# Conditioning rows in four buffers of their own instead of in the weight ring, scaled by ScalarE alone, the sum taken one body later

## The chip, the cores and the metric

The kernel runs on one core of one Trainium2 chip. The metric is device microseconds of one execution. The core has TensorE (matrix products, PE in the profile; PEld is its weight load), VectorE (DVE), ScalarE (ACT), GpSimd (POOL) and SyncE (SP, which only issues transfers). Each engine runs its own instructions in order, and semaphores tie them together.

## The reference

Two transformer blocks run on 256 tokens of width 2048, all in float32. The first block has chunked attention, pooling and a convolutional feed-forward; the second block is conditioned by a vector `c` and has a context of its own, 256 tokens long:

```python
def adaln(cond, w_ada, b_ada):
    return jnp.split(jax.nn.silu(cond) @ w_ada + b_ada, ADA_CHUNKS, axis=-1)   # 6 chunks
...
# first block
    z = rms_norm(x, pre_mix_g) @ w_in;  a = chunked_attention(...);  p = multiscale_pool(...)
    x = x + rms_norm(concat([a, p]) @ w_o, post_mix_g)
    up = causal_dwconv(rms_norm(x, pre_ffn_g) @ w_up, conv_w, conv_b)
    x = x + rms_norm((gelu(up[..., :D_FF]) * up[..., D_FF:]) @ w_down, post_ffn_g)
# second block
    m_lat, m_ctx = adaln(c, w_ada, b_ada), adaln(c_ctx, w_ada, b_ada)
    hc = rms_norm_2(ctx, norm1_g) * (1 + m_ctx[1]) + m_ctx[0]        # keys and values of the context
    h  = rms_norm_2(x, norm1_g) * (1 + m_lat[1]) + m_lat[0]
    ... attention A and B, gates ...
    x = x + m_lat[2] * merge_branches(o_a, o_b, g_a, g_b, w_br_a, w_br_b, w_out)
    h = rms_norm_2(x, norm2_g) * (1 + m_lat[4]) + m_lat[3]
    x = x + m_lat[5] * ((silu(h @ w_ff_gate) * (h @ w_ff_up)) @ w_ff_down)
```

Of the context only `m_ctx[0]` and `m_ctx[1]` are wanted. A modulation chunk is a vector of 2048, a product of one row with a matrix of 2048 rows.

## The kernel before

**Weights.** Every matrix streams from HBM in blocks of 128 partitions x 4 x 256 numbers, 512 KB, through a ring of four slots. SyncE loads block after block into `raw` (`load`, transfer in L434), once the low half of the block four entries earlier is made (semaphore `lo_done`). ScalarE rounds the block to `whi` (`hi`, L615), once TensorE has used up the block four entries earlier (`used`). VectorE takes the rest, `wlo` = `raw` - `whi` (`lo`, L1077). TensorE multiplies each block in 24 products (`multiply`, L1657 to L1661), low half and high half apart, for the precision of float32.

**Stages and bodies.** The work is a list of stages (L148 to L170), each one matrix or a part of it: w_in, w_o, up1_head, up1a, up1c, up1b, down1, up2, down2 of the first block; kv_head, kv, q, gates, branch_a, branch_b, out, glu1_head, glu1a, glu1b, fdown1, glu2, fdown2 of the second. A stage runs as a number of equal bodies, usually of 8 weight blocks (down1 12, down2 20), which make two groups of 256 output columns. The up stages carry the convolution on VectorE and ScalarE, glu the gated product.

**Conditioning.** `w_ada` is cut into 64 items of 256 output columns, 16 for the context and 48 for the tokens. An item is four blocks of 512 KB. The stages with `ada=1` work on one item per body: w_in 7, w_o 4, up1a 5, up1c 1, down1 4, up2 10, down2 2, kv 5, gates 8, branch_a 4, branch_b 2, out 4, glu1a 8. The four blocks lie in the same ring: `ADA_AFTER` puts one each behind the weight blocks 0, 2, 4 and 5 of a body, so that a body of 8 weights has 12 ring entries. ScalarE scales three of them by `silu(c)`, four activations each (L611), into `cond_products`, which lie in the memory of the `whi` slots. VectorE does the third block of the four itself, in `lo`, by multiply-add from `raw`. GpSimd adds up (`condition_body`): per scaled block one add of 512 columns (L475) and one or two of 256 (L479, or L481 and L483), and at the end one of 256 more with VectorE's sum (L488). At the end of the body TensorE sums over the partitions (`take_condition`, L1671, into `ada_sums`), and VectorE adds the bias and stores (`store_mods`, L1211, into `mods`). `mods` is first wanted at three places: VectorE's gain before the context (L1388, ahead of up1c's body), the gain before kv_head (L1434) and the gain before glu1_head (L1591).

**GpSimd's other work** stands in the same queue: the mask for the first attention comes behind the last item of w_in (L498), and keys and queries of the second block are turned in the kv and q stages and at the start of gates.

**Order.** It is written out by hand; there is no planner. Where an entry of the ring belongs to conditioning, the semaphore counts of the next one differ (`hi_done`, `lo_done` and `used` count 2 there).

## Time and profile before

| | |
|---|---|
| median of 3 runs | 2965.1 us (2961.32, 2965.1, 2965.9) |
| the profiled execution | 2970.62 us, its span 2968.8 us |
| TensorE busy | 2859.8 us, 96% of the span; weight load 2609.6 us, 88% |
| VectorE, ScalarE, GpSimd busy | 1887.4 us (64%), 1571.0 us (53%), 784.6 us (26%) |
| bytes moved | 610.72 MB, 206 GB/s in the mean |
| granted TensorE clock | 0.993 in the mean |

Busy time is what the engine spent in instructions; a stretch without it is a wait, and the profile names what ended most of it. The span is the time between the first and the last instruction of the profile. Shares over the whole span average over stages that have different limits, so that the rows further down are cut to single stages. Products overlap in TensorE: their starts, 0.12 us apart in the timeline, show the pace, not their lengths.

### The profile page before, as it was taken

Reading aid. Unit: us, or ns where it says so; the run is one execution under the profiler, and the core shown is the slowest. Engines: PE = TensorE matmul, PEld = TensorE weight load, DVE = VectorE, ACT = ScalarE, POOL = GpSimd, SP = SyncE. Lnnn points to the kernel's source line nnn. Section 1 sums busy time; section 2 is a strip of 40 time slices with the busy share of each in tenths; the row PEclk is TensorE's granted clock in tenths of the full one; section 3 lists DMA queues with packets and bytes.
Section 4 is the critical chain, followed back from the end, with each engine's and each line's share of the span. In section 5 each row is a group of like instructions: output and inputs, shape, how many; then the busy total and the mean of one; then the engine's idle time right before and its main releaser. Section 6 shows DMA issues by size and latency. Waiting matters only on the chain.

```text
span 2968.8 us, 54182 instructions
## 1 busy us (share of the span) xinstructions
PE 2859.8 (96%) x19302; PEld 2609.6 (88%) x19302; DVE 1887.4 (64%) x2292; ACT 1571.0 (53%) x2345; POOL 784.6 (26%) x650
## 2 busy tenths in 40 slices
PE   8998899999999999999999999999889999999999
PEld 8998899998899988888889888889888888888888
DVE  5666677866677776533356656767777665555554
ACT  5555566555566654332344666666656654344443
POOL 2454234303344421111102421234424420000000
PEclk9999999999999999999999999999999999999999
DMA  8874677667777775344556555577767876666665
GB/s 272 270 232 135 205 241 245 209 184 233 243 243 251 248 237 188 100 148 142 160 168 184 187 174 158 187 238 243 235 218 250 267 254 185 185 190 184 186 189 163
DMA packets 174597, 610.72 MB, mean 206 GB/s; under 512 B 19344, under 2 KB 27664, under 8 KB 174096
## 3 DMA queue, kind: packets, MB, share of 16 engines
q1 hardware_dynamic: 162432, 591.47, 63.2%
q10 hardware_dynamic: 10720, 12.51, 1.4%
q0 software_dynamic: 1328, 5.24, 0.5%
q8 instruction: 65, 1.06, 0.1%
q14 instruction: 52, 0.43, 0.0%
HBM read 598.66 MB, written 5.77 MB: 204 GB/s over the span
## 4 chain that ended last, share of the span: by engine, by line
PE 68%; DVE 12%; ACT 8%; DMA 6%; issue 5%; DVEq 1%; ACTq 0%; SPq 0%
PE acc L1657 21%; PE acc L1661 19%; PE acc L1659 8%; PE acc L1660 8%; DVE wlo L1077 4%; DMA raw<-w_ada 3%; ACT whi L615 3%; ACT cond_products L611 2%; DVE conv_out L1171 2%; PE acc L1645 1%; PE acc L1648 1%; PE acc L1647 1%; PE acc L1655 1%; PE sums L1879 1%; DMA raw<-w_fg 1%
## 5 line engine op out<-in xcount | busy, mean ns | idle before, releaser
L1077 DVE TENSOR_TENSOR wlo<-raw,whi 128x1024 fp32r<-128x1024 f32 x864 | 1130.4, 1319 | 857.9 <-ACT whi L615 856.5
L1661 PE MATMUL acc<-operand,wlo 128*128 128x256 f32 (+1 forms) x4816 | 1397.0, 290 | 0.0
L615 ACT ACTIVATE whi<-raw 128x1024 fp32r<-128x1024 f32 x864 | 908.5, 1057 | 912.5 <-PE acc L1661 510.5
L1659 PE MATMUL acc<-operand,whi 128*128 128x256 f32 (+1 forms) x3136 | 936.1, 298 | 65.3 <-DVE wlo L1077 47.3
L1661 PEld LDWEIGHTS acc<-operand,wlo 128*128 128x128 f32 x4816 | 922.5, 192 | 14.3
L1660 PE MATMUL acc<-operand,whi 128*128 128x256 f32 (+1 forms) x3136 | 925.4, 295 | 0.0
L1659 PEld LDWEIGHTS acc<-operand,whi 128*128 128x128 f32 x3136 | 604.4, 193 | 89.5 <-DVE wlo L1077 49.1
L1660 PEld LDWEIGHTS acc<-operand,whi 128*128 128x128 f32 x3136 | 604.8, 193 | 12.4
L1657 PE MATMUL acc<-operand,whi 128*128 128x512 f32 x1680 | 600.0, 400 | 8.5 <-DVE operand L1421 5.9
L475 POOL TENSOR_TENSOR cond_products<-cond_products 128x512 f32<-128x512 f32 x192 | 255.1, 1329 | 1278.0 <-ACT cond_products L611 1277.4
L1657 PE MATMUL acc<-ffn_act,whi 128*128 128x512 f32 x1344 | 474.5, 397 | 3.5 <-DVE wlo L1077 3.5
L611 ACT ACTIVATE cond_products<-raw,cond_silu 128x256 f32<-128x256 f32 x768 | 327.7, 498 | 250.2 <-PE acc L1661 155.6
L1657 PEld LDWEIGHTS acc<-operand,whi 128*128 128x128 f32 x1680 | 316.4, 188 | 84.9 <-issue 6.8
L1661 PE MATMUL acc<-ffn_act,wlo 128*128 128x256 f32 x1344 | 377.0, 281 | 0.0
L1657 PEld LDWEIGHTS acc<-ffn_act,whi 128*128 128x128 f32 x1344 | 252.8, 188 | 63.3 <-DVE wlo L1077 5.3
L1661 PEld LDWEIGHTS acc<-ffn_act,wlo 128*128 128x128 f32 x1344 | 254.6, 189 | 1.0
L483 POOL TENSOR_TENSOR cond_sums<-cond_sums,cond_products 128x256 f32<-128x256 f32 x128 | 165.6, 1294 | 10.0
L1645 PE MATMUL acc<-operand,whi 128*128 128x256 f32 x512 | 160.3, 313 | 0.0
L1648 PE MATMUL acc<-operand,wlo 128*128 128x256 f32 x512 | 145.0, 283 | 0.0
L1647 PE MATMUL acc<-operand,whi 128*128 128x256 f32 x512 | 144.9, 283 | 0.0
L481 POOL TENSOR_TENSOR cond_products<-cond_products 128x256 f32<-128x256 f32 x128 | 132.0, 1031 | 10.0
L1645 PEld LDWEIGHTS acc<-operand,whi 128*128 128x128 f32 x512 | 98.2, 192 | 20.8 <-issue 18.3
(219 smaller groups left out, 2451.3 us busy)
## 6 DMA issues: line engine op xcount, KB each, us to landing
raw<-w_ada SPq DMA_DIRECT2D x256, 512.0 KB, 4.4
raw<-w_in SPq DMA_DIRECT2D x224, 512.0 KB, 4.0
raw<-w_up SPq DMA_DIRECT2D x176, 512.0 KB, 4.5
raw<-w_down SPq DMA_DIRECT2D x88, 512.0 KB, 4.3
raw<-w_fg SPq DMA_DIRECT2D x88, 512.0 KB, 4.3
raw<-w_fu SPq DMA_DIRECT2D x88, 512.0 KB, 4.2
raw<-w_fd SPq DMA_DIRECT2D x88, 512.0 KB, 3.5
raw<-w_o SPq DMA_DIRECT2D x32, 512.0 KB, 4.3
```

What stands on the lines that cost most here:

```text
L475: pool.tensor_tensor(w[:, 0:2, :], w[:, 0:2, :], w[:, 2:4, :], ALU.add).then_inc(ada_ops, 1)
L483: pool.tensor_tensor(CA[:, 1, :], CA[:, 1, :], w[:, 0, :], ALU.add).then_inc(ada_ops, 1)
L611: ins = act.activation(prod[j % RING][:, x, :], raw[j % RING][:, x, :], ACT.Copy, scale=cond_silu(st, u, x))
L615: act.activation(whi[j % RING][:], raw[j % RING][:], ACT.Copy).then_inc(hi_done, 2 if st.entries[j % st.upb - 1] == (None, ADA_VEC) else 1)
L1077: dve.tensor_tensor(wlo[j % RING][:], raw[j % RING][:], whi[j % RING][:].bitcast(F32), ALU.subtract).then_inc(lo_done, 2 if prev[0] is Non ...
L1645: pe.matmul(half, h[:, x, f], mov[:, 0], start=first and m == 0, stop=False, skip_group_check=True)
L1647: pe.matmul(half, h[:, x, f], mov[:, 1], start=False, stop=False, skip_group_check=True)
L1648: ins = pe.matmul(half, l[:, x, f], mov[:, 0], start=False, stop=last, skip_group_check=True)
L1657: pe.matmul(both, h[:, x, f], mov, start=first, stop=False)
L1659: pe.matmul(out_, h[:, x, f], mov[:, 0], start=first, stop=False)
L1660: pe.matmul(out_, h[:, x, f], mov[:, 1], start=False, stop=False)
L1661: ins = pe.matmul(out_, l[:, x, f], mov[:, 0], start=False, stop=last)
```

## The change

Conditioning leaves the ring. It gets four slots `cond_rows` of 256 KB; an item is now eight halves of 256 KB. SyncE loads them behind the weight blocks that `SP_AT` names, counted from the body's start, so that those for counts of 8 and more fall into the next body (`late`); before that it waits until GpSimd has added up what lay in the slot (`SLOT_FREE`). ScalarE scales every half in place, two activations behind each of the eight high halves of a body. GpSimd adds half to half in `cond_pair`, 512 columns each, seven times, and then the two parts to `cond_sums`. TensorE takes the sum in the next body, behind its fourth block (`TAKE_AT`), VectorE stores behind its seventh low half (`STORE_AT`). The last item of out is taken behind the sums of squares (`flush`), those of the stages ahead of kv_head and gates in kv_head and q. The steps of VectorE and ScalarE that were placed by ring entry have new numbers for the body of 8 entries. On the host `w_ada` is laid out as 64 items (those of the context twice) behind 2 KiB of padding; a partition's row has 1 MiB + 2 KiB, before 768 KiB. The memory for the new buffers comes from a smaller scratch area.

```diff
-ADA_VEC = 2
-ADA_AFTER = (0, 2, 4, 5)
-ADA_ADDS = {0: 2, 1: 5, 3: 8}
-ADA_OPS = 9
+COND_SLOTS = 4
+COND_HALVES = 8
+COND_OPS = 8
+SP_AT = {5: (0,), 6: (1,), 7: (2,), 8: (3,), 10: (4, 5), 11: (6,), 12: (7,)}
+SLOT_FREE = (4, 5, 6, 7, 9, 9, 10, 11)
+TAKE_AT, STORE_AT = 3, 6
...
-            if ada and j in ADA_AFTER:
-                self.cond.append(len(self.entries))
-                self.entries.append((None, ADA_AFTER.index(j)))
         self.upb = len(self.entries)
+        self.late = {j - self.upb: h for j, h in SP_AT.items() if j >= self.upb} if ada else {}
+        self.flush = bool(ada) and kind == "out"
...
+    def half_of(n, half):
+        items = w_ada[:, 2 * GW:].rearrange("p (n k c) -> p n k c", k=KT, c=GW)
+        return items[:, ds(n, 1), 2 * half:2 * half + 2, :].rearrange("p g k c -> p (g k) c")
...
-        prod = [sb(f"cond_products{i}", [P, UK, GW], F32, 16512 + (RING + i) * unit_b) for i in range(RING)]
+        cond = [sb(f"cond_rows{i}", [P, 2, GW], F32, here(2 * GW * 4)) for i in range(COND_SLOTS)]
...
-        CA = sb("cond_sums", [P, 2, GW], F32, here(2 * GW * 4))
+        CP = sb("cond_pair", [P, 2, GW], F32, here(2 * GW * 4))
+        CA = sb("cond_sums", [P, GW], F32, here(GW * 4))
...
+            def cond_load(n, h):
+                sp.wait_ge(ada_ops, n * COND_OPS + SLOT_FREE[h])
+                sp.dma_start(cond[h % COND_SLOTS][:], half_of(n, h)).then_inc(cond_in[h % COND_SLOTS], 16)
+            def load(st, b, late):
                 for j, (gb, u) in enumerate(st.entries):
-                    if gb is None:
-                        src = block_of("ada", b + (st.ib - (ADA_CTX if st.ib >= ADA_CTX else 0)), UK * u)
-                    else:
-                        src = st.src(b, st.GB, gb, u)
-                    before = prior[j] if j < RING else st.entries[j - RING]
-                    if before[0] is None and before[1] != ADA_VEC:
-                        sp.wait_ge(hi_done, unit(st, b, j) - (RING - 1))
-                    else:
-                        sp.wait_ge(lo_done, unit(st, b, j) + 1)
+                    sp.wait_ge(lo_done, unit(st, b, j) + 1)
                     if st is st_inh and j in (0, 2):
                         first_rows(j // 2)
-                    sp.dma_start(raw[j % RING][:], src).then_inc(raw_in[j % RING], 16)
+                    sp.dma_start(raw[j % RING][:], st.src(b, st.GB, gb, u)).then_inc(raw_in[j % RING], 16)
                     if st is st_inh and j == RING - 1:
                         first_rows(2)
                         first_rows(3)
-            mark = lambda entries: [e[0] is None for e in entries]
-            prior = [(0, 0)] * RING
+                    for h in late.get(j, ()):
+                        cond_load(b + (st.ib - 1), h)
+                    if st.ada:
+                        for h in SP_AT.get(j, ()):
...
+                            cond_load(b + st.ib, h)
...
-                for i, u in enumerate(ADA_ADDS):
-                    j = st.cond[u]
-                    w = prod[j % RING]
-                    at = n * ADA_OPS + (0, *ADA_ADDS.values())[i]
-                    pool.wait_ge(hi_done, unit(st, b, j) + 1)
-                    pool.wait_ge(ada_ops, at + 1)
-                    pool.tensor_tensor(w[:, 0:2, :], w[:, 0:2, :], w[:, 2:4, :], ALU.add).then_inc(ada_ops, 1)
...
-                    if u == 0:
-                        pool.wait_ge(ada_red, n + 1)
-                        pool.tensor_tensor(CA[:, 1, :], w[:, 0, :], w[:, 1, :], ALU.add).then_inc(ada_ops, 1)
-                    else:
-                        pool.tensor_tensor(w[:, 0, :], w[:, 0, :], w[:, 1, :], ALU.add).then_inc(ada_ops, 1)
-                        pool.wait_ge(ada_ops, at + 3)
-                        pool.tensor_tensor(CA[:, 1, :], CA[:, 1, :], w[:, 0, :], ALU.add).then_inc(ada_ops, 1)
...
+                done = n * COND_OPS + COND_OPS
+                for h in range(1, COND_HALVES):
+                    pool.wait_ge(cond_made, n * COND_HALVES + (h + 1))
+                    pool.wait_ge(ada_ops, done + (h - 1))
+                    pool.tensor_tensor(CP[:], cond[0][:] if h == 1 else CP[:], cond[h % COND_SLOTS][:],
+                                       ALU.add).then_inc(ada_ops, 1)
+                    if between is not None and h in (1, 3, 5):
+                        between(h // 2)
+                pool.wait_ge(ada_ops, done + (COND_HALVES - 1))
+                pool.wait_ge(ada_red, n + 1)
+                pool.tensor_tensor(CA[:], CP[:, 0, :], CP[:, 1, :], ALU.add).then_inc(ada_ops, 1)
...
-            def hi(st, b, j, before=(0, 0), item=None):
-                gb, u = st.entries[j % st.upb]
-                if gb is None and u == ADA_VEC:
-                    return
+            def hi(st, b, j):
                 act.wait_ge(raw_in[j % RING], filled(st, b, j))
-                if before[0] is not None:
-                    act.wait_ge(used, unit(st, b, j) + 1)
-                elif before[1] != ADA_VEC:
-                    act.wait_ge(ada_ops, item * ADA_OPS + (ADA_ADDS[before[1]] + 1))
-                else:
-                    act.wait_ge(used, unit(st, b, j) + (1 - RING))
-                if gb is None:
-                    for x in range(UK):
-                        ins = act.activation(prod[j % RING][:, x, :], raw[j % RING][:, x, :], ACT.Copy,
-                                             scale=cond_silu(st, u, x))
-                    ins.then_inc(hi_done, 1)
-                    return
-                act.activation(whi[j % RING][:], raw[j % RING][:], ACT.Copy).then_inc(
-                    hi_done, 2 if st.entries[j % st.upb - 1] == (None, ADA_VEC) else 1)
+                act.wait_ge(used, unit(st, b, j) + 1)
+                act.activation(whi[j % RING][:], raw[j % RING][:], ACT.Copy).then_inc(hi_done, 1)
+            def condition(st, b, h):
+                n = b + st.ib
+                rows = cond[h % COND_SLOTS]
+                act.wait_ge(cond_in[h % COND_SLOTS], n * 32 + (h // COND_SLOTS + 1) * 16)
+                for x in range(2):
+                    ins = act.activation(rows[:, x, :], rows[:, x, :], ACT.Copy, scale=cond_silu(st, h, x))
+                ins.then_inc(cond_made, 1)
...
-                        hi(st, b, j, before, b + st.ib)
+                        hi(st, b, j)
                     elif st.next is not None:
-                        hi(st.next, 0, j - st.upb, before, b + st.ib)
-                    if st is st_dn1 and j == RING + 10:
+                        hi(st.next, 0, j - st.upb)
+                    if st.ada and j - RING < COND_HALVES:
+                        condition(st, b, j - RING)
...
-                    if u == ADA_VEC:
-                        n = b + (st.ib + j // st.upb)
-                        dve.wait_ge(raw_in[j % RING], filled(st, b, j))
-                        dve.wait_ge(ada_red, n + 1)
-                        for x in range(UK):
-                            w, c = raw[j % RING][:, x, :], cond_silu(st, u, x)
-                            if x:
-                                dve.wait_ge(ada_sum, n * (UK - 1) + x)
-                                ins = dve.scalar_tensor_tensor(out=CA[:, 0, :], in0=w, scalar=c, in1=CA[:, 0, :],
-                                                               op0=ALU.mult, op1=ALU.add)
-                            else:
-                                ins = dve.tensor_scalar(CA[:, 0, :], w, c, None, ALU.mult)
-                            ins.then_inc(lo_done if x == UK - 1 else ada_sum, 1)
...
+                    if owed and j - RING == STORE_AT:
+                        store_mods(b + (st.ib - 1))
...
-                if st.ada:
-                    store_mods(st, b)
+                if st.flush and final:
+                    store_mods(b + st.ib)
...
-                pe.wait_ge(ada_ops, n * ADA_OPS + (ADA_OPS + 1))
+                    ins.then_inc(used, 1)
+            def take_condition(n):
+                pe.wait_ge(ada_ops, n * COND_OPS + 2 * COND_OPS)
...
+                    if owed and j == TAKE_AT:
+                        take_condition(b + (st.ib - 1))
...
             sum_squares(6)
+            take_condition(st_u1a.ib - 1)
             body(st_u1h, 0)
...
-        "w_ada": by_block(a["w_ada_2"][0]), "w_in2": by_block(a["w_in_2"][0]), "w_bra": by_block(a["w_br_a_2"][0]),
+        "w_ada": np.concatenate([ada[:, 0, :2], ada[:, :ADA_CTX].reshape(P, -1, GW), ada.reshape(P, -1, GW)], axis=1).reshape(P, -1), "w_in2": by_block(a["w_in_2"][0]), "w_bra": by_block(a["w_br_a_2"][0]),
...
-    nc = bacc.Bacc("TRN2", target_bir_lowering=False, num_devices=1)
+    nc = bacc.Bacc("TRN2", target_bir_lowering=False, num_devices=1, dynamic_dma_scratch_size=4096)
```

SyncE, start of the first body of up2; `raw` are the ring's slots, `w_up` is its weight and `w_ada` conditioning. Before:

```order
L434 DMA raw0_49<-w_up 128x1024
L434 DMA raw1_50<-w_ada 128x1024
L434 DMA raw2_51<-w_up 128x1024
L434 DMA raw3_52<-w_up 128x1024
L434 DMA raw0_49<-w_ada 128x1024
L434 DMA raw1_50<-w_up 128x1024
L434 DMA raw2_51<-w_up 128x1024
L434 DMA raw3_52<-w_ada 128x1024
```

Now (L442 is the weight's transfer, L434 that of a half; `cond_rows3` at the second row is the last half of the stage before):

```order
L442 DMA raw0_49<-w_up 128x1024
L434 DMA cond_rows3_64<-w_ada 128x512
L442 DMA raw1_50<-w_up 128x1024
L442 DMA raw2_51<-w_up 128x1024
L442 DMA raw3_52<-w_up 128x1024
L442 DMA raw0_49<-w_up 128x1024
L442 DMA raw1_50<-w_up 128x1024
L434 DMA cond_rows0_61<-w_ada 128x512
L442 DMA raw2_51<-w_up 128x1024
L434 DMA cond_rows1_62<-w_ada 128x512
```

The slot of a weight block no longer changes with conditioning: four weight blocks lie in the four slots, and the halves have moved behind them.

ScalarE, part of a body of up2; `conv_out` is the convolution's step on ScalarE, `gate_act` its activation. Before:

```order
L615 ACTIVATE whi0_53<-raw0_49 128x1024
L611 ACTIVATE cond_products1_62<-raw1_50,cond_silu_78 128x256 x4
L671 ACTIVATE conv_out_71<-conv_in_70,vectors_76 128x256 x2
L615 ACTIVATE whi2_55<-raw2_51 128x1024
L615 ACTIVATE whi3_56<-raw3_52 128x1024
L623 ACTIVATE gate_act_72<-conv_out_71 128x512
```

Now:

```order
L600 ACTIVATE whi0_53<-raw0_49 128x1024
L608 ACTIVATE cond_rows0_61<-cond_rows0_61,cond_silu_79 128x256 x2
L600 ACTIVATE whi1_54<-raw1_50 128x1024
L608 ACTIVATE cond_rows1_62<-cond_rows1_62,cond_silu_79 128x256 x2
L600 ACTIVATE whi2_55<-raw2_51 128x1024
L608 ACTIVATE cond_rows2_63<-cond_rows2_63,cond_silu_79 128x256 x2
L600 ACTIVATE whi3_56<-raw3_52 128x1024
L608 ACTIVATE cond_rows3_64<-cond_rows3_64,cond_silu_79 128x256 x2
```

Three scalings of four activations have become eight of two, one behind every high half.

TensorE, from the end of out to the first block of glu1_head; `ada_sums` is the sum of an item over the partitions, `sums` the sums of squares, `acc` the products. Before:

```order
L1661 MATMUL acc<-operand,wlo_60 128x256
L1668 ISA
L1669 REGISTER_ALU
L1671 MATMUL ada_sums<-ident_ones,cond_sums 128x1 x2
L1694 REGISTER_ALU
L1694 COMPARE_AND_BRANCH
L1702 MATMUL sums<-rstd,ident_ones 128x256
L1705 MATMUL sums<-conv_out,ident_ones 128x256 x2
L1657 MATMUL acc<-operand,whi_53 128x512
```

Now:

```order
L1642 MATMUL acc<-operand,wlo_60 128x256
L1672 REGISTER_ALU
L1672 COMPARE_AND_BRANCH
L1680 MATMUL sums<-rstd,ident_ones 128x256
L1683 MATMUL sums<-conv_out,ident_ones 128x256 x2
L1651 MATMUL ada_sums<-ident_ones,cond_sums 128x1 x2
L1638 MATMUL acc<-operand,whi_53 128x512
```

The last item's sum has moved from the end of the loop's body to a place behind the sums of squares, and stands directly ahead of the next stage's products.

## Rows read from the trace of the kernel before

**Rows 1.** The windows of whole stages; times in us, instruction counts in brackets
```profile
core 0: us, PE busy (x) PEld busy (x) DVE busy (x) ACT busy (x) POOL busy (x), PEclk, DMA share, GB/s
560.00:650.00 90.00, 90.00 (x751) 89.94 (x750) 64.17 (x85) 43.33 (x51) 0.00 (x0) 1.00 0.64 192
820.00:1054.00 234.00, 219.65 (x1792) 215.53 (x1791) 187.59 (x240) 144.53 (x229) 98.08 (x83) 1.00 0.75 246
1640.00:1930.00 290.00, 279.45 (x2080) 246.36 (x2079) 191.77 (x319) 186.16 (x361) 80.77 (x68) 0.99 0.54 173
1945.00:2048.00 103.00, 95.92 (x755) 95.48 (x754) 68.89 (x71) 63.82 (x98) 42.70 (x34) 0.94 0.70 224
2060.00:2100.00 40.00, 34.21 (x279) 33.40 (x279) 30.60 (x35) 20.74 (x30) 16.59 (x14) 1.00 0.71 223
2112.00:2196.00 84.00, 80.64 (x667) 79.83 (x666) 63.58 (x75) 49.08 (x75) 39.97 (x33) 1.00 0.79 258
2245.00:2420.00 175.00, 172.84 (x988) 149.44 (x987) 124.90 (x136) 110.66 (x171) 88.03 (x68) 1.00 0.81 267
```

**Rows 2.** The list of waits of TensorE: total us, times, longest us
```profile
PE acc L1659 <- DVE wlo L1077: 47.3, 49, 8.7
```

**Rows 3.** The chain of waits in up2: start us, us, what
```profile
938.09 1.69 DVE wlo L1077
939.93 3.45 DMA raw<-w_ada
943.41 1.71 ACT cond_products L611 x4
```

**Rows 4.** The timeline of TensorE and VectorE in up2: start us, us, what
```profile
886.68 0.15 DVE L1211 TENSOR_TENSOR mods<-ada_sums,vectors 128x2 f32 x1
890.02 0.28 PE L1659 MATMUL acc<-operand,whi 128*128 128x256 f32 x1
890.14 0.28 PE L1660 MATMUL acc<-operand,whi 128*128 128x256 f32 x1
903.74 0.50 PE L1671 MATMUL ada_sums<-ident_ones,cond_sums 128*128 128x1 f32 x4
912.20 0.15 DVE L1211 TENSOR_TENSOR mods<-ada_sums,vectors 128x2 f32 x1
```

**Rows 5.** The groups of instructions on GpSimd by form
```profile
L475 POOL TENSOR_TENSOR cond_products<-cond_products 128x512 f32<-128x512 f32 x192 | 255.1, 1329 | 1278.0 <-ACT cond_products L611 1277.4 <-POOL tiles L528 0.4
L488 POOL TENSOR_TENSOR cond_sums<-cond_sums 128x256 f32<-128x256 f32 x64 | 78.0, 1218 | 5.0
```

**Rows 6.** The DMA issues of the page
```profile
raw<-w_ada SPq DMA_DIRECT2D x256, 512.0 KB, 4.4
tiles<-gates_spilled ACTq DMA_DIRECT2D x8, 256.0 KB, 4.3
```

**Rows 7.** The DMA queues of the page: packets, MB, share of 16 engines
```profile
q1 hardware_dynamic: 162432, 591.47, 63.2%
q10 hardware_dynamic: 10720, 12.51, 1.4%
```

**Rows 8.** The timeline at the end of w_in
```profile
201.26 0.52 POOL L498 MEMSET operand_scratch<- 64x512 f32 x1
205.33 1.06 ACT L615 ACTIVATE whi<-raw 128x1024 fp32r<-128x1024 f32 x1 [0.92 <-DMA raw<-w_o]
206.44 1.06 PE L1732 MATMUL turned<-ident_ones,tiles 128*128 128x128 f32 x8 [0.95 <-issue]
```

**Rows 9.** The timeline at the end of out
```profile
2205.36 1.04 ACT L615 ACTIVATE whi<-raw 128x1024 fp32r<-128x1024 f32 x1
2206.43 1.23 DVE L1077 TENSOR_TENSOR wlo<-raw,whi 128x1024 fp32r<-128x1024 f32 x1 [1.70 <-ACT whi L615]
2207.97 1.75 DVE L1288 RECIPROCAL rstd<-rstd 128x256 f32<-128x256 f32 x1
```

More of the change, by code:

```diff
@@ L81, in __init__ @@
         self.bodies = groups // per_body
-        self.entries, self.last, self.cond = [], [], []
+        self.entries, self.last = [], []
         self.across = across
@@ L122, in number @@
         n += st.ada * st.bodies
-    for st, after in zip(stages, stages[1:] + [None]):
-        st.next = after
+    for st, prior, after in zip(stages, [None] + stages[:-1], stages[1:] + [None]):
+        st.prior, st.next = prior, after
     assert n == ADA_ITEMS
@@ L238, in build @@
         astep = sem("astep")
+        cond_in = [sem(f"cond_in{i}") for i in range(COND_SLOTS)]
+        cond_made = sem("cond_made")
         ada_ops = sem("ada_ops")
-        ada_sum = sem("ada_sum")
         ada_red = sem("ada_red")
@@ L437, in load @@
                         first_rows(3)
-            mark = lambda entries: [e[0] is None for e in entries]
-            prior = [(0, 0)] * RING
-            for st in stages:
-                own = st.entries[-RING:]
-                first = mark(prior) != mark(own)
-                if first:
-                    load(st, 0, prior)
-                if st.bodies > int(first):
-                    with sp.Fori(int(first), st.bodies) as b:
-                        load(st, b, own)
-                prior = own
+                    for h in late.get(j, ()):
[3 more added lines that the diff above has]
+                            cond_load(b + st.ib, h)
+            for st in stages:
+                owed = st.prior.late if st.prior is not None else {}
+                peel = owed != st.late
+                if peel:
+                    load(st, 0, owed)
+                if st.bodies > int(peel):
+                    with sp.Fori(int(peel), st.bodies) as b:
+                        load(st, b, st.late)
             for n, (k0, k1) in enumerate(((0, 8), (8, 12), (12, 14), (14, KT))):
@@ L677, in body @@
                 for j in range(RING, RING + st.upb):
-                    before = st.entries[j - RING]
                     closing = final and st.kind in SUMMED and j - RING == st.last[-1]
@@ L1552, in _ @@
                 for j in range(RING, RING + st_g.upb):
-                    second = st_g.entries[j - RING][0] is not None and AT_B <= s + 1 < AT_B + NB_
+                    second = AT_B <= s + 1 < AT_B + NB_
                     if second:
@@ L1559, in _ @@
                         lo(st_ba, 0, j - st_g.upb)
[L1560 to L1561 removed]
+                    if b and j - RING == STORE_AT:
+                        store_mods(b + (st_g.ib - 1))
                     norms(NQ + s)
@@ L1684, in body, with run @@
                         sum_squares(insert)
-                if st.ada:
-                    take_condition(st, b)
-            def run(st, insert=None):
-                if insert is not None:
-                    body(st, 0, insert=insert)
-                    with pe.Fori(1, st.bodies) as b:
-                        body(st, b, fresh=False)
-                else:
-                    with pe.Fori(0, st.bodies) as b:
-                        body(st, b)
+                    if owed and j == TAKE_AT:
+                        take_condition(b + (st.ib - 1))
+            def run(st):
+                held = bool(st.ada)
+                peel = int(owes(st) != held)
+                if peel:
+                    body(st, 0, owed=owes(st))
+                with pe.Fori(peel, st.bodies) as b:
+                    body(st, b, owed=held)
             def sum_squares(i):
@@ L1784, in _ @@
             body(st_up1c, 0)
-            with pe.Fori(0, st_up1b.bodies - 1) as b:
-                body(st_up1b, b)
-            body(st_up1b, st_up1b.bodies - 1, insert=3)
+            body(st_up1b, 0)
+            with pe.Fori(1, st_up1b.bodies - 1) as b:
+                body(st_up1b, b, owed=False)
+            body(st_up1b, st_up1b.bodies - 1, insert=3, owed=False)
             run(st_dn1)
```

113 lines of the change are left out of this document (52 added, 61 removed).

## The prediction

> **What bounds the kernel now.** The page's busy shares come first: TensorE is busy for 96% of the span, so a change that touches no matrix product can win only in the rest and in the products that run slowly just after a wait. Then I cut the span into stages [rows 1]. In a stage without conditioning (560 to 650) TensorE is idle for 0.00 us, although VectorE and ScalarE do the same convolution work there as in the stage at 820 to 1054, which has conditioning and leaves TensorE idle for 234.00 - 219.65 = 14.35 us. The two differ in the ring. The list of waits names the low half of a weight block as what TensorE waits for, 49 times and 47.3 us, 8.7 of them at the start [rows 2].
>
> The chain of waits shows why [rows 3]: VectorE ends a low half, that frees a raw slot, the transfer of a conditioning block into it takes 3.45 us, and only then does ScalarE scale it. With four of twelve entries of a body belonging to conditioning, the four slots hold about three weight blocks, and the delay reaches TensorE.
>
> How long a body should be: products start every 0.12 us (890.02, 890.14); 8 blocks of 24 products make 23.04 us, and the small sum into ada_sums takes 0.50 us: 23.54 us [rows 4]. How long it is: one pair of modulations is stored per body, at 886.68 and 912.20, so 25.52 us [rows 4].
>
> **The change, part by part.**
>
> *The ring carries weights alone.* This is the gain. Convolution stages with conditioning (up1a, up1c, up2) have 5 + 1 + 10 = 16 bodies; 25.52 - 23.54 = 1.98 us each, 31.7 us. In branch_a TensorE is idle for 103.00 - 95.92 = 7.08 us, and the granted clock is 0.94, which means that 12% of the stretch ran at 1.2 GHz instead of 2.4 and lost 0.06 x 103 = 6.2 us behind these waits: 13.3 us, of which I take 12, since the root and reciprocal work at its start stays. Idle in branch_b is 5.79, in out 3.36, in glu1a 2.16 [rows 1]. In the gates stage 10.55 us are idle, but the attention's own steps cause most of it; between 0 and 10 I take 3. Sum: 31.7 + 12 + 5.8 + 3.4 + 2.2 + 3 = 58.1 us. The kv stage and down1 are full already and I count nothing there.
>
> *ScalarE scales eight halves instead of three blocks.* Four scalings take 1.71 us [rows 3], so a half of two takes 0.86 and eight take 6.9 us where 5.1 were spent. In the convolution stage ScalarE is busy for 144.53 of 234 us, 15.8 us per body; it becomes 17.5 of 23.5. That is hidden behind TensorE as long as its waits do not add up to more than 6 us per body: rival 1. VectorE loses its four multiply-adds, which costs and gains nothing on the path.
>
> *GpSimd* did three wide adds and six narrow ones per item; now it does seven wide ones at 1.33 and one narrow one at 1.22 [rows 5], 10.5 us inside a body of 23.5. Off the path except at two places below.
>
> *Transfers.* The bytes stay. A half of 256 KB may land as early as in proportion to its size, 2.2 us, or as late as another 256 KB read, 4.3, while a 512 KB block takes 4.4 [rows 6]; I take 4.3. SyncE issues it behind a weight block, once the low half four units earlier is made. ScalarE scales it behind the block's high half two or three units later. For seven halves that leaves 7.3 us, for the fifth 4.4: two units of 2.88, less 2.4 for high and low half, plus 1.06 for the next high half. So the fifth may hold ScalarE for some tenths, which the ring's lead of three units covers; without that lead it would be up to 1 us in each of 64 bodies. What stands behind a half in SyncE's queue is the next weight block. A half waits for GpSimd's add on the slot, and every such add follows a scaling that stands, in ScalarE's order, at least one high half before the low half for which SyncE waits anyway. So I cost this wait at nothing; rival 3 is the case that it isn't.
>
> Does a packet cost by its bytes or by its number? Halves have 2 KB per partition, blocks 4 KB. Queue q10 spent 1.4% of 16 engines on 10720 packets of 1167 bytes, 62 ns each, and q1 63.2% on 162432 of 3641 bytes, 185 ns [rows 7]: 53 and 51 ns per KB, so bytes decide, and I cost the split at nothing (bounds: 0, and a half as dear as a block, which is rival 2). On the layout, the row of w_ada grows from 768 KiB to 1 MiB + 2 KiB. The Trainium skill, "DMA: Bandwidth & Descriptors", section "Latency and other measured facts", tells of row pitches at large powers of two that slow copies from HBM (207 GB/s at 512 KiB, 164 at 2 MiB) and are mended by 4 KiB of padding, not by 192 bytes. The 2 KiB here lie between, no run shows them, and by that rule, were the padding too small, some of rival 2's chance would be due to it.
>
> *The sum is taken a body later.* TensorE's 0.50 us merely move. But at two ends of stages the last item is now late, since its last half is scaled behind the high half that TensorE's last block releases. (a) From w_in to the first attention TensorE waits for GpSimd's mask, which stands behind the last add. Before, the mask was done at 201.26 and the turn of tiles began at 206.44. Now: high half until 206.39, half 0.86, add 1.33, last add 1.22, mask 0.52 make 210.3, and 0.2 for the handover: 4.1 us later [rows 5, 8]. (b) From out to glu1_head the last modulation must be stored before the gain. High half until 2206.40, half 0.86, adds 1.33 and 1.22, TensorE 0.50, store and gain 0.4 make 2210.7, where the reciprocal began at 2207.97 [rows 9]: 2.7 us. At the ends of out and w_o ScalarE's root, too, stands behind one half more, 0.86; in out the store is later still, and in w_o I take 0 (up to 0.9). Together 6.8 us (bounds 4 and 9).
>
> **Sum.** -58.1 + 6.8 = -51.3 us. The profiled execution took 2970.6 us, 1.8 beyond its span, and would take 2919.3. The three runs shown have their median at 2965.1, and 2965.1 - 51.3 = 2913.8; I say 2913.
>
> **Rivals.**
>
> 1. *ScalarE becomes the pace of the convolution bodies.* For it: its order is fixed, it gains 1.8 us of work per body, eight new waits stand in front of high halves, and its waits for VectorE's steps stay. Were each half to hold it for some 0.9 us, a body would take 17.5 + 7.2 = 24.7 us or more. Against: a half lands before it is wanted, except the fifth, and the same order ran without idle time at 560 to 650. Price: the 16 bodies win 0.6 to 0.8 instead of 1.98, 20 us less: 2934.
>
> 2. *The transfers become the bound, and the kernel slower.* In glu1a the queues are busy for 0.81 of a body of some 23.5 us with 12 blocks [rows 1], 1.59 us per block. If a half cost as much as a block, 16 of them would need 25.4 us per body, 1.86 more than the forecast's 23.54. There are 45 eight-block bodies outside kv and gates (w_in 7, w_o 4, up 16, branch_a 4, branch_b 2, out 4, glu1a 8): 2913 + 84 = 2997. It decides from the point where a half costs over (23.5 - 12.7) / 8 = 1.35 us of the queues; by bytes it costs 0.80. Against it stand the two queues' times per KB, and glu1a itself, where 267 GB/s leave TensorE idle for no more than 2.16 us.
>
> 3. *SyncE is held by GpSimd,* that is, the ring isn't freed but tied to the adds by another wait. For it: GpSimd also turns keys and queries in front of the gates' conditioning, and a weight block stands behind each half. Against: TensorE's demand comes 3.5 us later than the earliest possible issue. Price: 3 us in each of the gates' 8 bodies, 24 us, with the 3 us of gain there lost: 2940.
>
> **Chances.** Forecast 0.68, rival 1 0.15, rival 2 0.10, rival 3 0.07. The forecast's own range: its low end is 2913, less 7.5 if all the idle time of the gates goes too, less 3 for smaller handovers, less up to 10 for the slow first products behind the other waits, which I did not count apart: 2892; its other end, with a fifth of the gain missing, is 2924. Rivals 1 and 3 end below 2950, also where both come in part, and below 2892 I leave 10 us for what the rows don't show of starts of stages. So 2882 to 2950 should hold the time eight times in ten. Runs of this kernel agree within about 0.2%, 6 us: below that no change can be told. Faster 0.87 (forecast, most of rivals 1 and 3), same 0.04, slower 0.09.
>
> **What would show it.** In the profile after: stored modulations 23.4 to 23.8 us apart in up2; TensorE's idle time there and in branch_b below a quarter of now, its clock 1.00 in branch_a; ScalarE waiting for cond_rows transfers only at fifth halves; the first turn of tiles 4 us behind the last product of w_in and the mask just before it. It would be wrong if SyncE's list of waits named GpSimd with more than some microseconds, if landing of w_ada halves rose over 5 us, or if TensorE still waited for low halves as often as now.

## The result and the profile after

The changed kernel takes 2950.1 us (median of 4 runs, 2946.81 to 2953.86), the kernel before 2965.5 in the same series: a ratio of 0.9944, 95% interval 0.9929 to 0.9959. It is faster, by 15 us; 52 were forecast, and 2950.14 lies just outside the range (2882 to 2950). The profiled execution took 2953.86 us. The page of the profile after begins (busy us, share of the span, instructions):

```profile
span 2952.1 us, 54312 instructions
PE 2854.9 (97%) x19302; PEld 2618.3 (89%) x19302; DVE 1797.3 (61%) x2036; ACT 1661.8 (56%) x2601; POOL 823.1 (28%) x586
```

Where the time went is read stage by stage. TensorE's products with low halves are all in the traces, 8 per weight block, so that counting them gives the last product of each stage. The lengths between those moments, in us (stages that moved by less than 1 us left out; the last column is an experiment told below):

| stage | before | after | forecast of the move | moved | halves one block earlier |
|---|---|---|---|---|---|
| w_in and w_o | 307.7 | 308.0 | +4.1 | +0.3 | 308.0 |
| up1a, up1c, up2 (16 bodies) | 408.7 | 406.2 | -31.7 | -2.5 | 377.0 |
| up1b, down1, down2 | 373.1 | 377.3 | 0 | +4.2 | 370.5 |
| gates | 318.6 | 309.7 | -3 | -8.9 | 309.2 |
| branch_a | 109.1 | 111.9 | -12 | +2.8 | 111.2 |
| branch_b | 53.8 | 47.0 | -5.8 | -6.8 | 47.0 |
| out | 98.9 | 93.9 | -3.4 | -5.0 | 93.9 |
| glu1_head | 33.3 | 36.4 | +2.7 | +3.1 | 36.4 |
| glu1a | 187.2 | 181.9 | -2.2 | -5.3 | 181.7 |

Two terms failed, the convolution bodies by 29.2 us and branch_a by 14.8; the other gains were 11.6 us larger than forecast, which hides a part of it. In the third row of the table, up1b takes 124.6 us instead of 118.5, down1 3.6 less and down2 1.7 more. At the start of up1b TensorE waits once for 7.1 us (2.2 before) for a low half, behind steps of the convolution and a gain on VectorE; the forecast had counted nothing there. The windows after, over the stages of [rows 1] (the first is part of up2, and the third of branch_a):

```profile
core 0: us, PE busy (x) PEld busy (x) DVE busy (x) ACT busy (x) POOL busy (x), PEclk, DMA share, GB/s
850.00:1010.00 160.00, 147.90 (x1203) 147.31 (x1202) 123.64 (x134) 104.75 (x180) 76.03 (x50) 0.98 0.71 238
1640.00:1920.00 280.00, 275.95 (x2071) 244.34 (x2071) 180.61 (x290) 193.99 (x385) 89.19 (x62) 1.00 0.57 179
1940.00:2030.00 90.00, 82.52 (x632) 82.00 (x632) 57.66 (x48) 57.34 (x92) 36.20 (x26) 0.91 0.69 219
2045.00:2085.00 40.00, 40.00 (x337) 40.00 (x336) 29.10 (x31) 27.95 (x44) 21.48 (x14) 1.00 0.83 257
2095.00:2178.00 83.00, 83.00 (x695) 83.00 (x695) 59.44 (x61) 58.58 (x95) 40.29 (x29) 1.00 0.83 268
2225.00:2400.00 175.00, 174.71 (x1014) 153.20 (x1013) 105.49 (x109) 126.99 (x207) 82.38 (x59) 1.00 0.86 276
```

In branch_b, out and glu1a TensorE has no idle time left, or 0.29 us. In up2 it is idle for 160 - 147.9 = 12.1 us (9.3 before in the same window). The list of waits of the same stretch of up2 names the holder:

```profile
ACT cond_rows L608 <- DMA cond_rows<-w_ada: 54.7, 21, 4.8
PE acc L1640 <- DVE wlo L1053: 12.1, 6, 2.6
```

ScalarE is busy for 104.75 us and waits 54.7 for halves, together 159.5 of 160: it sets the pace of these bodies. The chain of waits shows one turn of it (start us, us, what):

```profile
917.52 1.22 DVE wlo L1053
...
918.90 0.33 SPq L442
...
919.48 6.81 DMA cond_rows<-w_ada
...
926.73 0.29 ACT cond_rows L608
...
927.13 1.04 ACT whi L600
```

This is the chain of [rows 3] again, with another slot in it. VectorE ends a low half, SyncE may go on, a half of conditioning takes 6.81 us, and ScalarE, which serves its queue in order, makes the next high half only behind it; the next low half waits for that. Why the half is issued so late shows in the timeline of the same body:

```profile
908.04 3.21 DVE L1146 SCALAR_TENSOR_TENSOR conv_out<-conv_in,vectors,conv_out 128x256 f32<-128x256 f32 x4
908.86 0.33 SPq L434 DMA_DIRECT2D cond_rows<-w_ada  x1
914.15 4.58 DVE L1053 TENSOR_TENSOR wlo<-raw,whi 128x1024 fp32r<-128x1024 f32 x3
915.55 0.33 SPq L442 DMA_DIRECT2D raw<-w_up  x1
916.19 0.33 SPq L434 DMA_DIRECT2D cond_rows<-w_ada  x1
919.48 0.85 SPq L434 DMA_DIRECT2D cond_rows<-w_ada  x2
919.74 0.91 ACT L608 ACTIVATE cond_rows<-cond_rows,cond_silu 128x256 f32<-128x256 f32 x2 [4.43 <-DMA cond_rows<-w_ada]
926.31 0.91 ACT L608 ACTIVATE cond_rows<-cond_rows,cond_silu 128x256 f32<-128x256 f32 x2 [3.73 <-DMA cond_rows<-w_ada]
```

From 908.04 to 914.15 VectorE works off the convolution and makes no low half. SyncE issues nothing between 908.86 and 915.55, then four weight blocks and four halves within 6 us. The half with the 6.81 us is the fifth, one of the two issued at 919.48; the one with the wait of 4.43 us is the fourth, issued at 916.19. If ScalarE's scalings are numbered by half, the fourth and fifth halves hold it in up2 for 38.5 us (9 waits) and 32.9 us (10), the other six for 14.4 together.

### The profile page after: what moved, and what is told of

It reads as the page before. It is cut to its first block, busy times and chain, and to the rows that moved or that the text cites. A ratio compares the mean times of both kernels' runs of the same rounds, so it can differ in the third digit from the quotient of the medians.

```text
span 2952.1 us, 54312 instructions
## 1 busy us (share of the span) xinstructions
PE 2854.9 (97%) x19302; PEld 2618.3 (89%) x19302; DVE 1797.3 (61%) x2036; ACT 1661.8 (56%) x2601; POOL 823.1 (28%) x586
## 4 chain that ended last, share of the span: by engine, by line
PE 76%; DVE 8%; ACT 6%; DMA 5%; issue 5%; SPq 0%; DVEq 0%; ACTq 0%; POOL 0%; POOLq 0%
PE acc L1638 20%; PE acc L1642 20%; PE acc L1640 10%; PE acc L1641 10%; DMA cond_rows<-w_ada 5%; ACT whi L600 2%; DVE wlo L1053 2%; PE acc L1626 2%; ACT cond_rows L608 2%; PE acc L1629 2%; PE acc L1628 2%; PE acc L1636 1%; PE sums L1861 1%; DVE conv_out L1146 1%; PE acc L1869 1%
## 5 line engine op out<-in xcount | busy, mean ns | idle before, releaser
L1053 DVE TENSOR_TENSOR wlo<-raw,whi 128x1024 fp32r<-128x1024 f32 x864 | 1113.3, 1296 | 955.1 <-ACT whi L600 953.4
L483 POOL TENSOR_TENSOR cond_pair<-cond_pair,cond_rows 128x512 f32<-128x512 f32 x384 | 593.0, 1544 | 754.5 <-ACT cond_rows L608 753.3
L1640 PEld LDWEIGHTS acc<-operand,whi 128*128 128x128 f32 x3136 | 609.4, 194 | 71.8 <-issue 37.8
L1641 PEld LDWEIGHTS acc<-operand,whi 128*128 128x128 f32 x3136 | 609.6, 194 | 12.5
L608 ACT ACTIVATE cond_rows<-cond_rows,cond_silu 128x256 f32<-128x256 f32 x1024 | 459.6, 496 | 191.8 <-DMA cond_rows<-w_ada 190.0
L1638 PEld LDWEIGHTS acc<-operand,whi 128*128 128x128 f32 x1680 | 316.3, 188 | 78.6 <-issue 5.8
L483 POOL TENSOR_TENSOR cond_pair<-cond_rows,cond_rows 128x512 f32<-128x512 f32 x64 | 92.1, 1438 | 639.3 <-ACT cond_rows L608 639.3
L1626 PEld LDWEIGHTS acc<-operand,whi 128*128 128x128 f32 x512 | 97.7, 191 | 20.0 <-issue 19.3
L1628 PEld LDWEIGHTS acc<-operand,whi 128*128 128x128 f32 x512 | 97.9, 191 | 7.9 <-issue 7.9
```

Source lines behind the costliest of these rows:

```text
L483: pool.tensor_tensor(CP[:], cond[0][:] if h == 1 else CP[:], cond[h % COND_SLOTS][:], ALU.add).then_inc(ada_ops, 1)
L608: ins = act.activation(rows[:, x, :], rows[:, x, :], ACT.Copy, scale=cond_silu(st, h, x))
L1053: dve.tensor_tensor(wlo[j % RING][:], raw[j % RING][:], whi[j % RING][:].bitcast(F32), ALU.subtract).then_inc(lo_done, 1)
L1626: pe.matmul(half, h[:, x, f], mov[:, 0], start=first and m == 0, stop=False, skip_group_check=True)
L1628: pe.matmul(half, h[:, x, f], mov[:, 1], start=False, stop=False, skip_group_check=True)
L1638: pe.matmul(both, h[:, x, f], mov, start=first, stop=False)
```

## The experiments

The main theory, L: a half of conditioning is issued behind a low half that VectorE's convolution makes late, and ScalarE stands at it. Its rivals: T, the transfers are too slow; S, ScalarE has too much work; G, GpSimd's adds slow VectorE; P, the pitch of w_ada's rows slows the halves. Theory B is about branch_a. All ratios are to the kernel before in the same series.

**Halves one block earlier.**

```diff
-SP_AT = {5: (0,), 6: (1,), 7: (2,), 8: (3,), 10: (4, 5), 11: (6,), 12: (7,)}
+SP_AT = {4: (0,), 5: (1,), 6: (2,), 7: (3,), 9: (4, 5), 10: (6,), 11: (7,)}
```

> All halves are issued one weight block earlier (half 0 behind block 4, ... the fifth and sixth behind block 9). Theory L (a half is issued behind a low half that VectorE's convolution makes late, and ScalarE then stands at it): up1a, up1c and up2 fall from some 26 to 23.5 to 24.3 us per body, the whole by 25 to 35 us to about 2920. Theory T (the halves' transfers themselves are too slow for the queue): an earlier issue only lengthens the landing, within 5 us of 2950. Theories G (GpSimd's adds slow VectorE) and S (ScalarE has too much work): within 5 us of 2950.

Measured: 2915.0 us, 0.9819 (0.9803 to 0.9835). The window of up2:

```profile
850.00:1010.00 160.00, 160.00 (x1338) 160.00 (x1337) 143.04 (x153) 120.87 (x200) 83.84 (x55) 1.00 0.83 272
```

TensorE is idle for 0.00 us, and the 16 bodies give 31.7 us against before, 408.7 - 377.0, which is the forecast's term. Two stores in a row of the modulations, of the changed kernel and of this one:

```profile
879.56 0.15 DVE L1185 TENSOR_TENSOR mods<-ada_sums,vectors 128x2 f32 x1
905.80 0.15 DVE L1185 TENSOR_TENSOR mods<-ada_sums,vectors 128x2 f32 x1
```

```profile
884.54 0.15 DVE L1185 TENSOR_TENSOR mods<-ada_sums,vectors 128x2 f32 x1
908.01 0.15 DVE L1185 TENSOR_TENSOR mods<-ada_sums,vectors 128x2 f32 x1
```

26.24 us a body in the one, 23.47 in the other; over all ten bodies of up2 it is 25.6 and 23.5. The halves' median landing is the same in both, 4.4 us (4.9 in the window of up2): the transfers are no faster, they only start in time. Theory T falls, theory L stands.

**No transfers of halves.**

```diff
-                    for h in late.get(j, ()):
-                        cond_load(b + (st.ib - 1), h)
-                    if st.ada:
-                        for h in SP_AT.get(j, ()):
-                            cond_load(b + st.ib, h)
+                    if st is st_in and isinstance(b, int) and j == 5:
+                        for h in range(COND_SLOTS):
+                            cond_load(0, h)
...
-                act.wait_ge(cond_in[h % COND_SLOTS], n * 32 + (h // COND_SLOTS + 1) * 16)
+                act.wait_ge(in_ones, 16)
+                act.wait_ge(cond_in[h % COND_SLOTS], 16)
+                act.wait_ge(ada_ops, n * COND_OPS + SLOT_FREE[h])
...
-                    ins = act.activation(rows[:, x, :], rows[:, x, :], ACT.Copy, scale=cond_silu(st, h, x))
+                    ins = act.activation(rows[:, x, :], IO[:], ACT.Copy, scale=cond_silu(st, h, x))
```

> No half is loaded but the first four; ScalarE scales a constant tile of the same size instead, with the same eight scalings, and GpSimd adds as before: the transfers of w_ada and ScalarE's wait for them are left out, no other work. Theories L and T: the 16 convolution bodies run in 23.5 us, 35 to 42 us less than 2950, about 2912. Theories G and S: those bodies stay at 25 to 26 us, and the whole falls by less than 10 us.

Measured: 2915.4 us, 0.9816 (0.9800 to 0.9832), the bodies 23.5 us. Removing the transfers gains what issuing them earlier gains. ScalarE's eight scalings alone, theory S, hold nobody up.

**Small adds on GpSimd.**

```diff
-                    pool.tensor_tensor(CP[:], cond[0][:] if h == 1 else CP[:], cond[h % COND_SLOTS][:],
-                                       ALU.add).then_inc(ada_ops, 1)
+                    c = slice(0, GW if h == 1 else 8)
+                    pool.tensor_tensor(CP[:, :, c], (cond[0] if h == 1 else CP)[:, :, c],
+                                       cond[h % COND_SLOTS][:, :, c], ALU.add).then_inc(ada_ops, 1)
```

> Six of GpSimd's seven wide adds per item cover 8 columns instead of 256 in each part, so that GpSimd hardly works beside VectorE; most of the sum is left out. Theory G (the adds slow VectorE's steps, and these pace the convolution bodies): the 16 bodies fall by 1 to 2 us each, 16 to 32 us in all. Theories L, T and S: within 6 us of 2950.

Measured: 2910.7 us, 0.9810 (0.9794 to 0.9827). Against theory L's expectation, this opens the convolution bodies too: the 16 take 377.0 us. (Some 10 us more come from branch_a, below.) The groups of VectorE's low halves and convolution steps in up2 from 850 to 1010, first with the halves one block earlier and full adds, then with small adds (count, busy us, mean ns):

```profile
L1053 DVE TENSOR_TENSOR wlo<-raw,whi 128x1024 fp32r<-128x1024 f32 x55 | 89.1, 1637 | 8.8 <-ACT whi L600 8.6
L1146 DVE SCALAR_TENSOR_TENSOR conv_out<-conv_in,vectors,conv_out 128x256 f32<-128x256 f32 x56 | 36.2, 705 | 4.7 <-ACT conv_out L664 4.7
```

```profile
L1054 DVE TENSOR_TENSOR wlo<-raw,whi 128x1024 fp32r<-128x1024 f32 x55 | 73.9, 1363 | 36.9 <-ACT whi L601 36.8
L1147 DVE SCALAR_TENSOR_TENSOR conv_out<-conv_in,vectors,conv_out 128x256 f32<-128x256 f32 x56 | 24.2, 492 | 4.6 <-ACT conv_out L665 4.6
```

So GpSimd's adds lengthen VectorE's steps by a fifth to two fifths. The two runs differ in the halves' places as well, but the changed kernel's own trace agrees: the convolution steps that lie beside an add of conditioning for half of their time or more take 1151 ns in mean (35 steps), those beside none 492 (139). A shorter stretch on VectorE makes low halves, and with them the halves' issue, earlier: with small adds the fourth half's waits in up2 fall from 38.5 to 0.2 us, the fifth's from 32.9 to 21.0, which no longer reaches TensorE. That the earlier issue alone does this, and not the shorter low halves themselves, was not taken apart. But in the run with earlier halves VectorE is as slow as ever and TensorE has no idle time, so this slowing is not what bounds the body: it takes lead from the halves. Both are links of one loop, and either, removed, opens it.

**Only the fifth and sixth half earlier.**

```diff
-SP_AT = {5: (0,), 6: (1,), 7: (2,), 8: (3,), 10: (4, 5), 11: (6,), 12: (7,)}
+SP_AT = {5: (0,), 6: (1,), 7: (2,), 8: (3,), 9: (4, 5), 11: (6,), 12: (7,)}
```

> Only the fifth and the sixth half of an item are issued one weight block earlier (behind block 9 instead of 10). If the fifth half alone starts the loop, because it has one unit of lead less than the others (theory L5), the convolution bodies run in 23.5 to 24 us and the whole takes 2914 to 2924 us. If the others have too little lead as well (theory L8), the fourth half still holds ScalarE by some 2 us or more per body, the convolution bodies take 24.3 to 25.5 us and the whole 2928 to 2945.

Measured: 2917.2 us, 0.9829 (0.9813 to 0.9846), the bodies 23.5 us. The half that has one unit of lead less than the others starts the loop. The fourth half's waiting in up2 falls from 38.5 to 5.0 us with nothing changed in its own place: it was late as a consequence.

**All halves one block later.**

```diff
-SP_AT = {5: (0,), 6: (1,), 7: (2,), 8: (3,), 10: (4, 5), 11: (6,), 12: (7,)}
+SP_AT = {6: (0,), 7: (1,), 8: (2,), 9: (3,), 11: (4, 5), 12: (6,), 13: (7,)}
```

> All halves are issued one weight block later. Theory L: the lead of each half shrinks by a unit of 2.88 us; where ScalarE waits already, in the 16 convolution bodies and down1, a body becomes 1.5 to 3 us longer, and the fifth half begins to hold ScalarE in the other stages too: 2980 to 3040. Theory G (only the adds' slowing of VectorE counts, not the moment of the issue): within 8 us of 2950.

Measured: 3118.9 us, 1.0511 (1.0493 to 1.0528). The direction is theory L's, the size is not: 169 us more, where 30 to 90 were expected. The 16 convolution bodies take 53.6 us more, up2 28 of them (284.5 us); the rest is in other stages, also where halves had held ScalarE little: glu1a takes 210.5 us (181.9) and ScalarE waits there for 84.3 us in all (12.0), out 101.5 (93.9) with 34.7 (2.5). There, too, the lead had been only just enough.

**branch_a's wait in its first body only.**

```diff
-            run(st_ba)
+            body(st_ba, 0, owed=True)
+            with pe.Fori(1, st_ba.bodies) as b:
+                body(st_ba, b, fresh=False, owed=True)
```

> In branch_a TensorE waits for the evacuation of the group just before only in the first body, and in the other three for the group before that, as every other stage does. If this wait is what branch_a's idle time and low clock come from (theory B), the stage falls from 111.9 us to 101 to 104, the whole by 8 to 11 us. If they come from weights or conditioning being late (as the prediction had it), the stage stays within 2 us.

Measured: 2937.4 us, 0.9891 (0.9875 to 0.9908); branch_a 98.1 us, somewhat more gain than expected. In the changed kernel the timeline at the end of a body of branch_a is:

```profile
1964.06 1.77 DVE L1203 TENSOR_TENSOR operand<-tiles,operand 128x512 fp32r<-128x512 f32 x1
1965.75 0.68 DVE L1105 TENSOR_TENSOR tiles<-acc,tiles 128x512 f32<-128x512 f32 x1
1966.88 0.55 PE L1640 MATMUL acc<-operand,whi 128*128 128x256 f32 x1 [3.07 <-DVE tiles L1105]
```

TensorE waits 3.07 us for the evacuation of the group just before (the semaphore count asks for one group more than in other stages), and the first products after it run at the lower clock, 0.55 us for one instead of 0.28 (the granted clock from 1967 to 1971 is 0.50, 1.2 GHz, and 1.00 from 1955 to 1963). The kernel before has the same wait; its list of waits from 1942 to 2050 reads:

```profile
PE acc L1659 <- DVE tiles L1130: 6.8, 3, 3.0
PE acc L1659 <- ACT tiles L970: 1.5, 1, 1.5
PE acc L1659 <- DVE wlo L1077: 0.3, 1, 0.3
```

Low halves cost 0.3 us there. With the wait in the first body alone, the window that had 82.52 us busy and a clock of 0.91 becomes:

```profile
1940.00:2030.00 90.00, 90.00 (x746) 90.00 (x745) 68.28 (x55) 68.12 (x110) 44.55 (x30) 0.99 0.82 260
```

How long the wait is depends on GpSimd again. The step that VectorE does in front of the evacuation, in the changed kernel and in the run with small adds:

```profile
L1203 DVE TENSOR_TENSOR operand<-tiles,operand 128x512 fp32r<-128x512 f32 x4 | 6.9, 1719 | 0.0
L1204 DVE TENSOR_TENSOR operand<-tiles,operand 128x512 fp32r<-128x512 f32 x4 | 2.7, 681 | 0.0
```

With small adds TensorE waits there for 4.0 us instead of 7.5, the clock of the stage is 1.00, and it takes 101.5 us with the semaphore count as it was.

**Both, and the mask first.** The first of these takes the edits of the earlier halves and of branch_a; the second also moves the mask:

```diff
-            add_condition(st_in)
-            pool.wait_ge(ada_ops, st_o.ib * COND_OPS + COND_OPS)
             pool.wait_ge(in_att, 64)
             pool.memset(XC32[64:128, 0:4, :, 1, 192:256], -1e30).then_inc(masked, 1)
             pool.wait_ge(masked, 1)
+            add_condition(st_in)
+            pool.wait_ge(ada_ops, st_o.ib * COND_OPS + COND_OPS)
```

> All halves one weight block earlier, and branch_a's wait for the group just before only in its first body. The two act in different stages, so their gains add: 2915 less 13 gives 2900 to 2905.

> As the one with both, and GpSimd writes the mask of the first attention ahead of the first item of w_in instead of behind the last. If the mask is what TensorE waits for at the end of w_in (5.86 us in the trace of the changed kernel, 1.5 us before), w_in and w_o together fall by 3 to 5 us, the whole to 2896 to 2901. If the first steps of the attention wait for something else that is as late, less than 1.5 us.

Measured: 2903.9 us, 0.9782 (0.9766 to 0.9798), and 2896.3 us, 0.9758 (0.9741 to 0.9774). The second beats both kernels, before by 73 us in the same series (2969.0), the changed one by 54 (2950.1, in another series). Its w_in and w_o take 8.1 us less than the first's, more than the wait of 5.9 us for the mask. The granted clock is lower around the wait as well, as the windows from 204 to 220 of the two show (the clock is the third number from the end):

```profile
204.00:220.00 16.00, 7.61 (x38) 6.34 (x37) 7.00 (x13) 7.12 (x15) 13.54 (x16) 0.71 0.39 125
```

```profile
204.00:220.00 16.00, 11.10 (x77) 9.19 (x75) 10.89 (x27) 10.45 (x29) 13.18 (x15) 1.00 0.42 139
```

**The row of w_ada.** The changed kernel with 0 and with 4 KiB ahead of the items instead of 2, and the best kernel with each (the edit is shown for 4 KiB):

```diff
-        items = w_ada[:, 2 * GW:].rearrange("p (n k c) -> p n k c", k=KT, c=GW)
+        items = w_ada[:, 4 * GW:].rearrange("p (n k c) -> p n k c", k=KT, c=GW)
...
-        "w_ada": np.concatenate([ada[:, 0, :2], ...
+        "w_ada": np.concatenate([ada[:, 0, :4], ...
```

> The changed kernel with w_ada laid out without the 2 KiB ahead of the items, so that a partition's row has 1 MiB exactly. If the row pitch slows the halves (theory P, rival 2's part), their median landing rises from 4.4 us to 5 or more and the time by 10 us or more over 2950, most of it in the convolution stages, where ScalarE waits for halves. Theory L alone: landing within 0.3 us of 4.4, time within 8 us of 2950.

> The changed kernel with 4 KiB ahead of the items instead of 2 KiB. If 2 KiB are too little (theory P), the landing of a half falls below 4.1 us and the time by 5 to 20 us below 2950. Theory L alone: landing within 0.3 us of 4.4, time within 8 us of 2950.

> The kernel with halves one block earlier, branch_a's wait once and the mask first, with 4 KiB ahead of the items of w_ada instead of 2 KiB. If the landing of a half counts only through ScalarE's wait for it (theory L), and this wait is nearly gone here, the time stays within 5 us of 2896, with the landing near 3.9 us as in the run with 4 KiB before. If the pitch also costs elsewhere (weights land later behind slow halves), 5 to 15 us less.

> The same kernel with nothing ahead of the items (row of 1 MiB exactly). Theory L: landing near 4.8 us, the time within 5 us of 2896. If the layout without padding has a gain of its own (the changed kernel became 10 us faster with it), 5 to 12 us less; if the pitch costs also where nothing waits, 5 to 15 us more.

Measured with the changed kernel: 2940.2 us without padding, 0.9903 (0.9886 to 0.9919), and 2933.6 with 4 KiB, 0.9886 (0.9870 to 0.9903); with the best one 2897.0, 0.9760 (0.9743 to 0.9777), and 2895.6, 0.9751 (0.9734 to 0.9767). The DMA issues without and with 4 KiB on the changed kernel (the last number is the median landing):

```profile
cond_rows<-w_ada SPq DMA_DIRECT2D x512, 256.0 KB, 4.8
```

```profile
cond_rows<-w_ada SPq DMA_DIRECT2D x512, 256.0 KB, 3.9
```

With 2 KiB it is 4.4, and on the best kernel 5.1, 4.4 and 4.0. The landing falls with the padding both times. That is the direction of the rule of the Trainium skill, "DMA: Bandwidth & Descriptors", section "Latency and other measured facts", that rows at a large power of two are mended by 4 KiB of padding. The time follows the landing only while ScalarE waits: on the best kernel the three layouts differ by less than the runs do. In the changed kernel 4 KiB gain 16 us, but no padding gains 10 (the ratios say 17 and 12) although its halves land later, against both theories. The fifth half's waits in up2 fell from 32.9 to 12.9 us there and the fourth's stayed (39.7). Why is open; as long as the loop is closed, its time seems to hang on which transfers fall together, and that was not tested.

## Why the prediction was wrong, point by point

*The step that failed: "For seven halves that leaves 7.3 us, for the fifth 4.4 ... So the fifth may hold ScalarE for some tenths, which the ring's lead of three units covers".* It counted the lead in TensorE's units, as if a low half were made as soon as its high half. In the convolution stages VectorE is away for 6 us at a time, SyncE's next issue waits for it, and of 4.4 us nothing is left against a landing of 4.4 to 6.8. The fifth half holds ScalarE by 3.3 us a body in up2 and draws the fourth along, and as ScalarE then makes the next high half late, the delay feeds itself. The 16 bodies gained 2.5 us instead of 31.7. With the fifth half one unit earlier they gain the whole 31.7: the length of a free body, 23.54 us, was right.

*branch_a, -12 forecast, +2.8 measured.* The idle time of [rows 1] was put down to the ring without asking its list of waits, which names VectorE's evacuation. The change leaves that wait in place, and makes it longer: 7.5 us instead of 6.8, since the step in front of the evacuation (L1203) now takes 1719 ns, before 1041. Its removal gives 13.8 us.

*GpSimd "off the path".* Its adds slow VectorE, and this is one of the two links that close the loop. The term had no number for it. In branch_a they make the wait longer, as told above.

*What held.* branch_b, out, glu1a and the gates gained 26.0 us, forecast 14.4. Slow first products, which the low end of the range had left room for, explain little of the rest: the granted clock was 1.00 in the windows of branch_b, out and glu1a before, and 0.99 in that of the gates [rows 1]. The rows also covered only a part of each stage, and an idle time leaves out what a product's length hides (0.28 us at starts 0.12 apart [rows 4]); how much each of these makes was not measured. The handovers were right. The mask begins at 210.03 and ends at 210.55, where 210.3 was worked out for its end; the reciprocal behind the last modulation begins 7.4 us after out's last product, 4.6 before, so 2.8 later where 2.7 were forecast.

```profile
210.03 0.52 POOL L499 MEMSET operand_scratch<- 64x512 f32 x1
...
210.69 3.80 PE L1710 MATMUL turned<-ident_ones,tiles 128*128 128x128 f32 x16 [5.86 <-POOL operand_scratch L499]
```

The turn begins 4.25 us later than in [rows 8], 4.1 forecast. That w_in and w_o together lost only 0.3 is due to the rest of these stages: w_in's bodies take 1.1 us less, and w_o 1.4 more, although the wait in front of the turn grew from 0.95 to 5.86. glu1_head lost 3.1, forecast 2.7.

*The rivals.* Rival 1 named the right engine: ScalarE paces the convolution bodies, with 17.1 us of work and 9.0 of waiting in one of 26.2 (104.75 and 54.7 of 160 us), where 17.5 and 7.2 were worked out. It took the waits to be spread over eight halves; they are at two. The short lead of the fifth half stood in the forecast's own working and was costed at nothing, so that this rival got 0.15. Rival 2's bytes cost as the forecast said:

```profile
q1 hardware_dynamic: 199296, 591.49, 63.9%
```

That is 23% more packets than in [rows 7] for the same bytes and share. Rival 3's wait is in SyncE's list with almost nothing:

```profile
SPq L442 <- DVE wlo L1053: 2138.8, 828, 51.6
...
SPq L434 <- POOL cond_pair L483: 1.6, 5, 0.3
```

With the halves one block earlier the same list has 214.2 us of it, 344 waits of at most 1.7, and the convolution bodies lose nothing by it.

## What to carry to other kernels

Count the lead of a prefetch from the latest moment at which its issuer can be released, not from the mean pace: look for the longest stretch of other work on the engine whose semaphore releases it. A transfer that an engine with an ordered queue must await is part of the critical loop even if its buffer is its own; one unit more of lead gained 35 us here, one unit less cost 169 (all halves in both). And before the idle time of a stage is booked as gain, its own list of waits must name what the change removes.

## What the runs showed of the hardware

GpSimd's wide adds (128x512) lengthened VectorE's steps with two operands in SBUF: the convolution step took 705 ns beside them and 492 beside adds of 16 columns, the low half 1637 and 1363. In branch_a the step L1203 took 1719 ns with the wide adds and 681 with the small ones. The Trainium skill, "SBUF — State Buffer", section "SBUF: two separate sides", says that a VectorE instruction with two SBUF inputs contends with a GpSimd instruction that reads SBUF; the trace agrees. A row of exactly 1 MiB landed a 256 KB half in 4.8 to 5.1 us, 4 KiB more in 3.9 to 4.0.
